# A decoder trunk's two output stages: the sample tokens in four groups of 32 partitions

### What is the reference?

```python
for i in range(DEPTH):
    if i < N_A_LAYERS:
        h, sh, st = _rwkv7_mixer(...)         # ends with  branch @ w_out
    else:
        if i == N_A_LAYERS:
            k, v = _shared_kv(x, kv_ln_g, kv_ln_b, w_kv)   # _layer_norm(x) @ w_kv, 1024 -> 512
        h = _swa_mixer(...)                   # ends with  branch @ w_out
    x = _layer_norm(DEEPNORM_ALPHA * x + h, ln_g[i], ln_b[i])
    x = x + jax.nn.sigmoid(x @ ple_w_gate[i]) * (p[i] @ ple_w_proj[i])
```

### Which lines change?

The sample tokens leave the row of tiles, so layer 0 has three tiles and layer 1 two. They are laid out anew: partitions 32g to 32g+15 hold the 16 tokens with channels 256g to 256g+255 (g = 0 to 3), so that one tile of 128x256 holds all. A product on it (`s_gemm`) is made of four products per block of 128 input channels, each with 32 columns of stationary tokens and 256 moving columns of the weight (128 for keys and values), whose outputs lie in the four groups of 32 partitions. The high half of the weight is multiplied as full float32 with the tokens (in place of two FP22 products), the low half in bf16. The mean and variance of a token are summed over the groups by a small product with a constant matrix, and the root is taken on GpSimd. The pieces of this work are put at fixed places in the steps 0, 1 and 2 of every engine's list. Loads and stores are made in four parts. `phase_b` loads only the 16 used rows of the sample tile and zeroes the rest.

```diff
+GROUPS = 4
+QUARTER = D // GROUPS
+LANES = P // GROUPS
...
-    n_tiles = HALO + OWN + 1 - base
+    n_tiles = HALO + OWN - base
...
+            def s_load_y():
+                sp.wait_ge(s_zeroed, 2)
+                for g in range(GROUPS):
+                    sp.dma_start(s_z[tokens_of(g), :], source[s_rows(), channels_of(g)]).then_inc(s_y_loaded, 16)
+
+            def s_load_xp():
+                for g in range(GROUPS):
+                    sp.dma_start(s_x[tokens_of(g), :], io["x_rows" if shared else "x1"][s_rows(), channels_of(g)]).then_inc(s_x_loaded, 16)
+                sp.dma_start(s_pT[:, :, :], io["p_tiles"][layer, HALO + OWN, :, :, 0:LANES]).then_inc(s_x_loaded, 16)
...
             load_y(0, 0)
+            s_load_y()
             cuts.load(sp, 0, range(2))
             load_xp(0, 0)
+            s_load_xp()
             cuts.load(sp, 0, range(2, 4))
             load_y(1, 1)
             load_par(0, io["ln_g"][layer:layer + 1, :], ln_loaded)
             load_par(1, io["ln_b"][layer:layer + 1, :], ln_loaded)
+            s_load_par(((s_gain, io["ln_g"][layer:layer + 1, :]), (s_bias, io["ln_b"][layer:layer + 1, :])), s_par_loaded)
...
+            def s_turn(n):
+
+                if n == 1:
+                    pe.wait_ge(s_y_loaded, 16 * GROUPS)
+                else:
+                    pe.wait_ge(s_normed, n - 1)
+                src = s_sig if n == 3 else s_z
+                for i in range(2):
+                    last = nc.tensor.transpose(s_first[:, i * P:(i + 1) * P], src[:, i * P:(i + 1) * P], m["ident"])
+                last.then_inc(s_turn_filled, 1)
+
+            def s_gemm(w, low, width):
+
+                for half in ((w.bitcast(F32), s_turned), (low, s_rough)) if low is not None else ((w, s_turned),):
+                    mat, src = half
+                    for j in range(NB):
+                        first = j == 0 and src is s_turned
+                        done = j == NB - 1 and (src is s_rough or low is None)
+                        for g in range(GROUPS):
+                            last = nc.tensor.matmul(s_second[lanes(g), 0:width], src[:, j % 2, lanes(j // 2)],
+                                                    mat[:, j, g * width:(g + 1) * width], start=first, stop=done,
+                                                    tile_position=(0, g * LANES))
+                return last
+
+            def s_out():
+                pe.wait_ge(s_turn_taken, 1)
+                pe.wait_ge(s_rough_ready, 1)
+                s_gemm(w_out, w_out_low, QUARTER).then_inc(s_out_filled, 1)
+
+            def s_mean(n):
+
+                if n == 1:
+                    pe.wait_ge(s_set, 6)
+                pe.wait_ge(s_part_ready, n)
+                nc.tensor.matmul(s_first[:, 0:2], s_mean_of[:, :, :].rearrange("p g i -> p (g i)"), s_part[:, :], start=True, stop=True).then_inc(s_mean_filled, 1)
+
+            def s_gate():
+                pe.wait_ge(s_turn_taken, 2)
+                pe.wait_ge(s_rough_ready, 2)
+                s_gemm(w_gate, w_gate_low, QUARTER).then_inc(s_gate_filled, 1)
+                pe.wait_ge(s_x_loaded, 16 * (GROUPS + 1))
+                for j in range(PLE // P):
+                    for g in range(GROUPS):
+                        last = nc.tensor.matmul(s_first[lanes(g), :], s_pT[:, j, :], w_proj[:, j, channels_of(g)],
+                                                start=(j == 0), stop=(j == PLE // P - 1), tile_position=(0, g * LANES))
+                last.then_inc(s_proj_filled, 1)
+
+            def s_keys():
+                pe.wait_ge(s_turn_taken, 3)
+                pe.wait_ge(kv_w_loaded, 16)
+                s_gemm(w_kv, None, P).then_inc(s_kv_filled, 1)
...
+                        if second and h == 0:
+                            s_mean(1)
                 if second:
                     turn_z()
+                    s_turn(2)
+                if t == 0:
+                    s_out()
+                if t == 2 and shared:
+                    s_mean(2)
...
+                        if second and h == 1:
+                            s_gate()
+                        if t == 2 and shared:
+                            if h == 0:
+                                s_turn(3)
+                            else:
+                                s_keys()
...
+            def s_take(n):
+                act.wait_ge(s_turn_filled, n)
+                nc.scalar.copy(s_turned[:, :, :].rearrange("p i t -> p (i t)"), s_first[:, :]).then_inc(s_turn_taken, 1)
+                if n < 3:
+                    act.wait_ge(s_turn_taken, n)
+                    nc.scalar.copy(s_rough[:, :, :], s_turned[:, :, :]).then_inc(s_rough_ready, 1)
...
+            def s_root(n):
+                pool.wait_ge(s_var_ready, n)
+                nc.gpsimd.tensor_tensor(s_rstd[:, :], s_var[:, :], s_half[:, :], ALU.pow).then_inc(s_rstd_ready, 1)
...
+            def s_sum():
+                dve.wait_ge(s_out_filled, 1)
+                dve.wait_ge(s_x_loaded, 16 * (GROUPS + 1))
+                nc.vector.scalar_tensor_tensor(out=s_z[:, :], in0=s_x[:, :], scalar=ALPHA, in1=s_second[:, :], op0=ALU.mult, op1=ALU.add).then_inc(s_z_ready, 1)
+                dve.wait_ge(s_z_ready, 1)
+                s_statistics(1)
...
+            def s_variance(n):
+
+                dve.wait_ge(s_mean_filled, n)
+                nc.vector.tensor_copy(s_all[:, :], s_first[:, 0:2]).then_inc(s_all_ready, 1)
+                dve.wait_ge(s_all_ready, n)
+                nc.vector.tensor_tensor(s_var[:, :], s_all[:, 0:1], s_all[:, 0:1], ALU.mult).then_inc(s_msq_ready, 1)
+                dve.wait_ge(s_msq_ready, n)
+                nc.vector.scalar_tensor_tensor(out=s_var[:, :], in0=s_all[:, 1:2], scalar=LN_EPS, in1=s_var[:, :], op0=ALU.add, op1=ALU.subtract).then_inc(s_var_ready, 1)
+
+            def s_norm(n, dst, gain, shift):
+
+                dve.wait_ge(s_rstd_ready, n)
+                nc.vector.tensor_scalar(dst[:, :], s_z[:, :], s_all[:, 0:1], s_rstd[:, 0:1], ALU.subtract, ALU.mult).then_inc(s_scaled, 1)
+                dve.wait_ge(s_scaled, n)
+                dve.wait_ge(s_par_loaded, 16 * 2 * GROUPS * n)
+                nc.vector.tensor_tensor(dst[:, :], dst[:, :], gain[:, :], ALU.mult).then_inc(s_gained, 1)
+                dve.wait_ge(s_gained, n)
+                nc.vector.tensor_tensor(dst[:, :], dst[:, :], shift[:, :], ALU.add).then_inc(s_normed, 1)
...
+                if t == 1:
+                    s_variance(1)
+                    s_norm(1, s_z, s_gain, s_bias)
...
+                if t == 0:
+                    s_sum()
+                if t == 1:
+                    s_combine()
...
+                if t == N - 1:
+                    sp.wait_ge(sample_zeroed, 3)
+                used = DSEQ if t == N - 1 else P
+                sp.dma_start(x[t][0:used], io["x1"][(t + HALO) * P:(t + HALO) * P + used, :]).then_inc(x_loaded[t], 16)
```

More of the change, by code:

```diff
@@ L1828, in apply, with lanes, tokens_of, channels_of @@
         nc.gpsimd.tensor_tensor(buf, buf, self.bias, ALU.add).then_inc(self.done_ready, 1)
+GROUPS = 4
+QUARTER = D // GROUPS
+LANES = P // GROUPS
+def lanes(g):
+    return slice(g * LANES, (g + 1) * LANES)
+def tokens_of(g):
+    return slice(g * LANES, g * LANES + DSEQ)
+def channels_of(g):
+    return slice(g * QUARTER, (g + 1) * QUARTER)
 def phase_out(nc, m, io, out_sems, layer, w_out, w_out_low):
@@ L1865, in phase_out @@
         sig, c = sb("sig", [P, D]), sb("c", [P, D])
+        spare = m.all[:, 1:, :].rearrange("p a c -> p (a c)")
+        s_x, s_z, s_sig, s_gain, s_bias, s_kv_gain, s_kv_bias = (spare[:, i * QUARTER:(i + 1) * QUARTER] for i in range(7))
+        s_turned = sb("s_turned", [P, 2, P])
+        s_rough = sb("s_rough", [P, 2, P], BF16)
+        s_kv, s_mean_of = sb("s_kv", [P, P]), sb("s_mean_of", [P, GROUPS, LANES])
+        s_pT = sb("s_pT", [P, PLE // P, LANES])
+        s_stats, s_mv, s_part, s_all = sb("s_stats", [P, 6]), sb("s_mv", [P, 2]), sb("s_part", [P, 2]), sb("s_all", [P, 2])
+        s_var, s_rstd, s_half = sb("s_var", [P, 1]), sb("s_rstd", [P, 1]), sb("s_half", [P, 1])
         bank = lambda name: ctx.enter_context(nc.psum_tensor(f"out{layer}_" + name, [P, 512], F32))
@@ L1869, in phase_out @@
         pproj, pkv = bank("pproj"), bank("pkv")
+        s_first, s_second = pkv[:, 0:QUARTER], pkv[:, QUARTER:2 * QUARTER]
+        s_zeroed, s_set, s_mask_order = sem("s_zeroed"), sem("s_set"), sem("s_mask_order")
+        s_y_loaded, s_x_loaded, s_par_loaded, s_stored = (sem(f"s_{n}") for n in ("y_loaded", "x_loaded", "par_loaded", "stored"))
+        s_turn_filled, s_turn_taken, s_rough_ready = (sem(f"s_{n}") for n in ("turn_filled", "turn_taken", "rough_ready"))
+        s_out_filled, s_gate_filled, s_proj_filled, s_kv_filled = (sem(f"s_{n}_filled") for n in ("out", "gate", "proj", "kv"))
+        s_z_ready, s_sig_ready, s_u_ready, s_x1_ready, s_kv_ready = (sem(f"s_{n}_ready") for n in ("z", "sig", "u", "x1", "kv"))
```

(114 more changed lines are left out.)

### What does the profiler show before the change?

How to read it: one execution, slowest core, us unless ns; L and a number is a source line. 1 busy time by engine, 2 the same in 40 slices (tenths; PEclk the granted TensorE clock), 3 DMA queues, 4 the chain that set the end, 5 groups by cost and what they waited for, 6 DMA issues and landing times. The chain is left out here.

```text
span 1940.6 us, 39535 instructions; the slowest of 8 cores (1910.3 to 1940.6 us)
## 1 busy us (share of the span) xinstructions
PE 1637.1 (84%) x16428; PEld 1151.4 (59%) x16564; DVE 1103.8 (57%) x1970; ACT 773.6 (40%) x1346; POOL 448.5 (23%) x314
## 2 busy tenths in 40 slices
PE   5999999999669489999999999787765997799688
PEld 3555556555335377777777777777653553576554
DVE  5666766756376466666666666666444431444352
ACT  3444454433252254444454444333222321543331
POOL 1212221201036233333333333224110221000020
PEclk8999999999889699999999999898856998797799
DMA  6343333366672332222222222433336311802230
GB/s 164 126 168 126 120 124 117 129 209 193 181 230 98 110 89 78 74 82 67 78 79 89 67 89 56 118 113 106 105 120 196 110 47 54 250 12 76 88 132 19
DMA packets 134156, 217.81 MB, mean 112 GB/s; under 512 B 55142, under 2 KB 56966, under 8 KB 133980
## 3 DMA queue, kind: packets, MB, share of 16 engines
q1 hardware_dynamic: 133980, 215.28, 35.1%
HBM read 153.37 MB, written 61.88 MB: 111 GB/s over the span
## 5 line engine op out<-in xcount | busy, mean ns | idle before, releaser
L1486 ACT CAST a_tu<-a_pm 128x512 f16<-128x512 f32 x198 | 116.8, 590 | 250.0 <-PE a_pu L1298 250.0
L566 POOL TENSOR_TENSOR a_rn<-a_ss,a_minus_half 128x8 f32<-128x8 f32 x34 | 82.7, 2432 | 425.0 <-DVE a_ss L628 425.0
L702 PE MATMUL a_pk<-a_wk,a_mix_high 128*128 128x512 f32 x272 | 157.1, 578 | 15.1 <-DVE a_mix_low L592 14.5
L1618 DVE TENSOR_TENSOR a_sc<-a_psc,masks 128x512 f32<-128x512 f32 x136 | 87.6, 686 | 128.4 <-PE a_psc L1256 104.6
L1565 POOL TENSOR_TENSOR a_sc<-a_sc,masks 128x512 f32<-128x512 f32 x68 | 99.2, 1460 | 260.5 <-DVE a_sc L1618 260.5
L1296 PE MATMUL a_pm<-a_tu,a_mp 128*128 128x64 f16 x1584 | 124.6, 196 | 26.3 <-DVE a_mp L1658 26.3
L1658 DVE TENSOR_TENSOR a_mp<-a_pm,masks 128x512 f16<-128x512 f32 x198 | 128.2, 680 | 14.1 <-PE a_pm L1286 14.0
L1296 PEld LDWEIGHTS a_pm<-a_tu,a_mp 128*128 128x128 f16 x1584 | 107.5, 100 | 36.6 <-DVE a_mp L1658 31.5
L1298 PE MATMUL a_pu<-a_mp,a_tu 128*128 128x64 f16 x1584 | 124.0, 196 | 0.0
L1486 ACT CAST a_tu<-a_pu 128x512 f16<-128x512 f32 x198 | 118.5, 598 | 0.0
L1298 PEld LDWEIGHTS a_pu<-a_mp,a_tu 128*128 128x128 f16 x1584 | 105.2, 100 | 9.7
(11 more groups left out here) (337 smaller groups left out, 4533.5 us busy)
## 6 DMA issues: line engine op xcount, KB each, us to landing
factors<-a_stage SPq DMA_DIRECT2D x110, 256.0 KB, 2.4
a_wr<-in_a_w_in SPq DMA_DIRECT2D x8, 2048.0 KB, 10.2
a_xs<-in_x_tiles SPq DMA_DIRECT2D x21, 516.0 KB, 4.2
tok_b<-a_bh SPq DMA_DIRECT2D x34, 256.0 KB, 2.1
tok_k<-a_kh SPq DMA_DIRECT2D x34, 256.0 KB, 2.4
a_fac_a<-factors SPq DMA_DIRECT2D x17, 512.0 KB, 5.2
a_fac_t<-factors SPq DMA_DIRECT2D x17, 512.0 KB, 4.3
a_fac_k<-factors SPq DMA_DIRECT2D x17, 512.0 KB, 5.5
```

The source lines that it names most:

```text
L566: nc.gpsimd.tensor_tensor(rn[:, :], ss[:, :], minus_half[:, :].to_broadcast([P, HH]), ALU.pow).then_inc(rn_ready, 1)
L702: nc.tensor.matmul(out, high[:, j, :], w_high[:, j, cols], start=(j == 0), stop=False)
L1486: last = nc.scalar.copy(half_cols(tu[t % 2][:, group[g], i, :], b, i), src)
L1618: nc.vector.tensor_tensor(sc[:, 0:2 + t % 2:1 + t % 2, 4 * q + e:4 * q + 4:2, :], psc[e][:, :].rearrange("p (i n c) -> p n i c", i=2, n=2) ...
```

### What were the times without the change?

| what | value |
|---|---|
| median of 3 runs | 1943.01 us (1938.67 to 1970.53) |
| profiled execution | 1942.32 us, span 1940.6 us on core 0 |
| spans of the cores | 1910.3 to 1940.6 us |
| TensorE busy | 1637.1 us (84%) |
| VectorE busy | 1103.8 us (57%) |
| output stage of layer 0, from its first load to its last store | about 1450 to 1644 us |
| output stage of layer 1 | 1828.6 to 1940.6 us |
| last pieces of the gate weight split, layer 0 | VectorE at 1506.31, after 3.93 us of waiting |
| the same, layer 1 | VectorE at 1864.02, after 0.70 us |
| issue of one load on SyncE's queue in these stages | 0.32 to 0.61 us |

### Faster or slower?

Change in run time: -1.4%.

The changed kernel takes 1916.18 us (median), against 1940.84 us for the kernel before in the same rounds. The ratio is 0.9863, with a 95% interval of 0.983 to 0.9896: 1.4% faster, about 27 us (20 to 33 us by the interval). The ratio, its interval and the profiles are of fast runs alone: one run in four of either kernel was slow, over 1.5% above the fastest, and the medians include it. The profiled execution took 1916.61 us, with a span of 1914.9 us on core 4.

The account below looks back on a forecast made before the run. The prediction took both output stages as bound by TensorE and in series with everything else. Its terms, -60.8 + 32 + 6 + 8 + 2 - 1 = -14 us, gave 1926 us, range 1906 to 1952 us.

Parts of the forecast that it names:

- a tile is worth its period: Both output stages: removing one tile each shortens the span by its period, 34.3 us in layer 0 and 26.5 us in layer 1.
- the packed products: Output stages: two large products per stage at 8 us each, between 17 us in sequence and 4.3 us overlapped; 32 us added.
- the row taken as evidence against overlap: Four instructions of 128 columns, outputs in two halves: 0.69 us, said to be no less than 0.43 us one after another.
- the wait for the mean: Step 1 of each output stage: inserted statistics chain waits behind VectorE's last split weight piece; some 4 us a stage, 8 us.
- the extra loads: Output stages: loads ahead of the last split weight piece delay it, part of the 4 us a stage.
- The remaining small products: Output stages: turns, embedding product, keys and values add 6 us.
- The branch nearer to full overlap: Large packed products: with the four column groups nearer to full overlap, the sum would be -25 us.
- The strongest rival: Column groups do not overlap: large products 17 us each, 36 us more, keys and values some 5 us more; about 1967 us.

### Why the forecast of a small gain was right, and its sum too cautious

**The main cause.** Taking the sample tile out of the row of tiles saves 60.5 us: with the tile left out of both output stages and nothing in its place, the kernel took 1881.32 us, 0.9689 of the time before. The packed work that replaces it (the 16 tokens in four groups of 32 partitions, and thin products for them) costs about 34 us of that, and the rest, 27 us or 1.4%, is the measured gain. It depends on the four column groups working at once: with the same products ordered group after group the kernel took 1942.21 us, 1.0016 of the time before, and nothing was left of the gain.

**Right: a tile is worth its period.** The prediction took the distance between the last additions of successive tiles, 34.3 us in layer 0 and 26.5 us in layer 1, together 60.8 us. TensorE has next to no gaps in the middle of these stages (before, one of 0.33 us between 40 and 125 us after the start of layer 0's), and the start and the last tile of a stage, with their waits, stay whatever the number of tiles. The kernel without the tile gave 60.5 us.

**Mis-sized: the packed products.** The prediction said 8 us for each of the four large products, a value between 17 us in sequence and 4.3 us at full overlap. They take 4.3 to 4.5 us each. That is 18 us, not 32 us, and the largest error of the sum, 14 us. Four float32 instructions of 32 stationary and 256 moving columns, one per group, start within about 20 ns, and the next four come 216 ns after the first four, which is also the distance of two instructions in one group. So the overlap is fourfold and complete. The page "TensorE: Matmul & The Clock Gate" of the Trainium skill, section "Part 3: Packing small matmuls — row/col tiling", describes this for outputs in different groups of 32 partitions, with a few nanoseconds between the starts. The trace agrees, with steps of 5 to 8 ns within four. The same section gives 2.38 times for three such tiles; here four groups gain the full factor of four in a long series.

**Misread: the row taken as evidence against overlap.** The prediction read one row of the first mixer, four instructions of 128 moving columns into two halves of the partitions in 0.69 us, as a sign that such products follow one another, since 0.43 us was what they would need in sequence. That row says the opposite. The granted clock there was 0.50, the lower of the two levels (1.2 GHz), and the 0.43 us were taken from rows at the clock of 1.00; at the lower level the sequence would need 0.86 us, more than the 0.69 us of the row. The row merges two products of two instructions each, and the single records start at 1439.769, 1439.776, 1440.037 and 1440.043 us: in pairs, 7 ns apart. So the trace of the kernel before already showed two halves at work together. The middle value of 8 us came from this misreading and from no measured duration.

**Not foreseen: part of the packed work is free.** Before, TensorE waited 4.3 us in each stage for the second tile's low parts, as here on core 0:

```profile
1495.52 0.80 PE L702 MATMUL out_pout<-w_out,out_yT_high 128*128 128x512 f32 x1 [4.34 <-DVE out_yT_low L2119]
```

VectorE came to these low parts late, behind the statistics of the first tile. The packed output product now stands ahead of the second tile's turn (its transposition on TensorE), VectorE does the statistics meanwhile, and the wait is 1.85 us on every core. So 2.5 us of each stage's first packed product cost nothing, 5 us in all. No run moves the product elsewhere; without the sample tile and the packed work the wait was 4.34 us again.

**Right in kind, too small: the wait for the mean.** The prediction put 4 us per stage on TensorE waiting in step 1 for statistics that VectorE computes behind the last weight pieces, 8 us in all. The waits were 6.5 and 5.1 us (medians over the cores), and up to 10.38 us on the slowest core in layer 1. After the wait of layer 0 the granted clock was 0.77 over 7.1 us on the slowest core, a mixture of 1.2 and 2.4 GHz, and half an output product took 7.2 us there, 7.8 us in the mean of the cores. Without the wait it took 5.6 us, at a clock of 1.00. With the sum moved ahead of the weight's split on VectorE, and nothing else changed, the kernel took 1900.25 us, 0.980 of the time before. That makes the order on VectorE worth 12 us, where the term stood at 8 us. The prediction named the extra loads as a second reason. The last weight piece is indeed split later, 35.1 us after the stage's start in place of 33.4 us in layer 0 and 33.9 us in place of 30.7 us in layer 1 (medians over the cores). But the packed product ahead of it in the chain delays it too: when each packed product was 8.4 us longer and the loads were the same, it came another 6.7 and 5.6 us later. No run separates the two.

**Not foreseen: a wait behind the packed keys.** In layer 0 TensorE waits 2.39 us on every core before the next tile's keys and values, as both write the same output bank and the copy that takes the packed keys out of it stands in ScalarE's list behind a square root that waits for VectorE. TensorE (in a view that ends at 1580 us) and ScalarE on core 4:

```profile
1575.68 4.94 PE L209 MATMUL out_pkv<-out_w_kv,out_cT 128*128 128x512 f32 x7 [2.39 <-ACT out_s_kv L2240]
...
1575.18 0.20 ACT L1814 ACTIVATE out_kvln_rstd<-out_kvln_rstd 128x1 f32<-128x1 f32 x1 [3.55 <-DVE out_kvln_rstd L1810]
1575.29 0.25 ACT L2240 COPY out_s_kv<-out_pkv 128x128 f32<-128x128 f32 x1
```

**The sum again.** Against the forecast of -14 us, the products give 14 us more and the hidden part 5 us more. The wait for the mean takes some 4 us back and the wait behind the keys 2.4 us. That makes about -27 us, as measured. The remaining small products (turns, embedding, keys and values), put at 6 us, come out near it: with the early sum, TensorE was busy 23.4 us longer in the two stages than without the tile, and the four large products are 18 of that, which leaves 5 us. The terms of 2 to 5 us are smaller than the measurement's interval, so their sum supports them and doesn't prove them.

The range (1906 to 1952 us) held 1916.18 us, but the gain is nearly twice the forecast one. The branch nearer to full overlap, named in the prediction at -25 us, is what came. That it fits to 2 us is partly luck: the overlap was complete, which alone would give -28 us, and the free part of 5 us happened to cancel most of the 6.4 us of waits. The strongest rival, no overlap at all, is refuted by the starts of the four groups.

### What carries over to other kernels?

A tile that is mostly padding costs a whole period of the engine that bounds the stage, so compare the cost of packed work with the period and not with the share of useful rows. Put products that go to different column groups next to each other, with the loop over groups innermost: here the same products took 4.5 us in that order and 12.9 us group after group. A row of a profile must be read at the clock that it ran at, and one that merges several instructions hides their starts: this is how the evidence for overlap was taken for evidence against it. When a side chain is woven into in-order lists, look for what stands ahead of each of its links on every engine: here one line in VectorE's list was worth nearly half as much again as the gain.

### What did the runs show of the hardware that was not expected?

Instructions of neighbouring column groups overlap even where only the border between two groups brings them together. In the kernel that goes group after group, starts are 216 ns apart within a group, but at each change of group pairs start 6 to 30 ns apart for about four instructions of each group. At the border between the float32 and the bf16 half, a bf16 instruction is recorded at 1501.54 us, ahead of three float32 ones that precede it in the program (from 1501.75 us). By these recorded starts, TensorE starts an instruction for a free group while earlier ones for a busy group still wait.

Small VectorE operations took about six and about ten times their usual length beside GpSimd. Timeline of VectorE and GpSimd in the changed kernel, layer 0, core 4:

```profile
1546.36 0.41 DVE L2333 TENSOR_TENSOR masks<-masks,out_pkv 128x256 f32<-128x256 f32 x1
1546.59 2.39 POOL L1826 TENSOR_TENSOR out_c<-out_c,out_par 128x1024 f32<-128x1024 f32 x1 [15.25 <-DVE out_c L1821]
1546.81 2.45 DVE L2335 TENSOR_TENSOR masks<-masks 128x256 f32<-128x256 f32 x1
1549.06 2.44 POOL L1828 TENSOR_TENSOR out_c<-out_c,out_par 128x1024 f32<-128x1024 f32 x1
1549.30 0.43 DVE L2302 BATCH_NORM_STATS2 out_s_stats<-masks 128x6 f32<-128x256 f32 x1
...
1549.98 1.54 DVE L2307 TENSOR_TENSOR out_s_part<-out_s_mv 128x1 f32<-128x1 f32 x1
```

The addition of 128x256 at 1546.81 has both operands in SBUF and takes 2.45 us, ending just after GpSimd's operation ends; an addition of the same shape takes 0.42 us elsewhere in the stage. The product at 1546.36 has one operand in PSUM and takes 0.41 us, about half of it before GpSimd starts. The same happens at GpSimd's next operation: a 128x1 product of two SBUF operands at 1549.98 takes 1.54 us, to GpSimd's end at 1551.50, and 0.16 us elsewhere, while the statistics at 1549.30, with one operand, take their usual 0.43 us. All eight cores show both. The page "SBUF — State Buffer" of the Trainium skill, section "Summary: rules for kernel authors", says that with two SBUF inputs on VectorE and SBUF reads on GpSimd, the second to issue stands still until the first is done. These rows agree. Whether the delay costs the kernel time is not shown; no run tests it.
